# Differential attention: rotating accumulator banks, and another order of work where two units join

**Profiler page.** How to read it: one execution, slowest core, us unless ns; L and a number is a source line. 1 busy time by engine, 2 the same in 40 slices (tenths; PEclk the granted TensorE clock), 3 DMA queues, 4 the chain that set the end, 5 groups by cost and what they waited for, 6 DMA issues and landing times.

```text
span 2002.5 us, 36775 instructions; the slowest of 8 cores (1987.2 to 2002.5 us)
## 1 busy us (share of the span) xinstructions
PE 1867.7 (93%) x13169; PEld 945.1 (47%) x13308; DVE 970.6 (48%) x1541; ACT 1091.4 (55%) x1612; POOL 317.4 (16%) x425
## 2 busy tenths in 40 slices
PE   1798999999999988999999999999999998899999
PEld 1244666444444455444444366654444444544444
DVE  1685555733124378533248745564322436864311
ACT  2677999532017687632038799964311768963200
POOL 1452111000005400000015411100000350000000
PEclk8898999999999989999999999999999998999999
DMA  9687655366338872386355675544834677325451
GB/s 184 136 163 159 117 100 97 60 123 121 73 63 150 181 230 78 61 149 107 67 90 127 175 136 100 105 84 83 144 69 85 116 178 215 110 43 95 79 121 43
DMA packets 61449, 231.20 MB, mean 115 GB/s; under 512 B 18144, under 2 KB 18272, under 8 KB 42848
## 3 DMA queue, kind: packets, MB, share of 16 engines
q0 software_dynamic: 35504, 160.53, 46.4%
q1 hardware_dynamic: 25776, 68.32, 9.8%
HBM read 346.36 MB, written 37.75 MB: 192 GB/s over the span
## 4 chain that ended last, share of the span: by engine, by line
PE 70%; ACT 12%; DMA 8%; issue 6%; DVE 3%; POOL 0%; ACTq 0%; DVEq 0%; SPq 0%; another core or an unknown queue 0%; POOLq 0%
PE ps L930 22%; PE ps L916 22%; ACT work L1015 7%; PE ps L722 6%; PE ps L904 6%; PE ps L785 4%; PE ps L729 3%; DMA nk<-work 3%; DMA nv<-vst 2%; PE ps L767 2%; DMA slab<-w_qk 2%; PE ps L690 1%; DMA slab<-w_ada 1%; ACT work L1033 1%; PE ps L872 1%
## 5 line engine op out<-in xcount | busy, mean ns | idle before, releaser
L916 PE MATMUL ps<-hT,slab 128*128 128x512 bf16 x2002 | 443.6, 379 | 5.3 <-ACT hT L974 2.8
L930 PE MATMUL ps<-work,slab 128*128 128x512 bf16 x2005 | 440.6, 379 | 2.3
L1015 ACT ACTIVATE work<-ps 128x1024 bf16<-128x1024 f32 x320 | 304.8, 1024 | 24.5 <-PE ps L767 24.3
L930 PEld LDWEIGHTS ps<-work,slab 128*128 128x128 bf16 x2048 | 200.4, 98 | 241.6
L916 PEld LDWEIGHTS ps<-hT,slab 128*128 128x128 bf16 x2048 | 199.4, 98 | 242.6 <-issue 4.6
L722 PE MATMUL ps<-hT,slab 128*128 128x512 bf16 x1004 | 244.8, 385 | 17.6 <-DMA slab<-w_qk 10.2
L785 PE MATMUL ps<-work 128*128 128x129 bf16 x2560 | 205.0, 222 | 1.9 <-issue 0.8
L1248 DVE SCALAR_TENSOR_TENSOR xT_sb<-ps,modT,xT_sb 128x512 f32<-128x512 f32 x64 | 48.0, 751 | 303.9 <-PE ps L930 303.9
L785 PEld LDWEIGHTS ps<-work 128*128 128x128 bf16 x2560 | 148.4, 98 | 74.6 <-issue 67.5
L963 ACT ACTIVATE sqs<-xT_sb 128x512 bf16<-128x512 f32 x70 | 43.4, 628 | 239.5 <-DVE xT_sb L1248 225.9
L722 PEld LDWEIGHTS ps<-hT,slab 128*128 128x128 bf16 x1024 | 100.6, 99 | 140.9 <-issue 26.8
(11 more groups left out here) (136 smaller groups left out, 2156.0 us busy)
## 6 DMA issues: line engine op xcount, KB each, us to landing
slab<-w_fc POOLq DMA_DIRECT2D x64, 1024.0 KB, 8.7
slab<-w_ada POOLq DMA_DIRECT2D x48, 1024.0 KB, 9.4
slab<-w_qk POOLq DMA_DIRECT2D x16, 1024.0 KB, 10.7
nk<-work SPq DMA_DIRECT2D x64, 256.0 KB, 4.4
nv<-vst SPq DMA_DIRECT2D x64, 256.0 KB, 4.0
tabs<-bias SPq DMA_DIRECT2D x16, 896.0 KB, 6.3
hT<-bias SPq DMA_DIRECT2D x16, 896.0 KB, 5.1
slab<-w_v POOLq DMA_DIRECT2D x8, 1024.0 KB, 10.1
```

What stands on the lines that cost most here:

```text
L916: ins = e.matmul(bank(n % 4), slab(it)[:, kc * 512 + (f % 4) * 128:kc * 512 + (f % 4) * 128 + 128], h3[:, kc, half(hf)], start=kc == 0, st ...
L930: ins = e.matmul(bank(g % 4), slab(it)[:, kc * 128:(kc + 1) * 128], h1T[:, kc, half(hf)], start=kc == 0, stop=kc == 31)
L1015: e.activation(out=PT[(n % 160 + 4) % 6], in_=ps[:, 1024 * (n % 2):1024 * (n % 2) + 1024], func=AF.Exp, scale=0.125)._wait_ge(sd_mm, n + 1 ...
```

**Old kernel.**

| | before |
|---|---|
| median of 3 runs | 2001.59 us (1999.08 to 2145.84) |
| the profiled execution: its own time, its span | 2004.07 us, 2002.5 us |
| cores, span | 1987.2 to 2002.5 us |
| TensorE busy | 1867.7 us (93%) |
| ScalarE busy | 1091.4 us (55%) |
| VectorE busy | 970.6 us (48%) |
| exponentials of the score tiles (L1015) | 320, 304.8 us, mean 1024 ns |
| value matmuls (L785) | 2560, 205.0 us |
| score matmuls (L767) from own keys | 512, 101.6 us |

**Computes.**

```python
def modulation(cond, w_ada_l, b_ada_l):
    m = (jax.nn.silu(cond) @ w_ada_l + b_ada_l)[:, None, :]
    return jnp.split(m, 6, axis=-1)

def diff_attend(q, k, v, lam, lambda_init, g_sub):
    B, Tq = q.shape[0], q.shape[1]
    s = jnp.einsum('bqhmd,bkhmd->bhmqk', q, k).astype(jnp.float32) * (DIFF_DK ** -0.5)
    p = jax.nn.softmax(s, axis=-1)
    a = p[:, :, 0] - lam * p[:, :, 1]
    o = jnp.einsum('bhqk,bkhe->bqhe', a.astype(v.dtype), v)
    o = rms_norm(o, g_sub) * (1.0 - lambda_init)
    return o.reshape(B, Tq, DIFF_HEADS * DIFF_DV)
```

**Change tried.** The 8 accumulators lie in three of the four banks 4 to 7, and the three rotate by one bank from unit to unit, so that one bank of a new unit was not an accumulator of the unit before. The transpose goes through the unit's third accumulator bank, and the modulation matmuls of this stage write into four columns behind the accumulators of its second bank; their sum with the bias is made by VectorE between the second and third copy of the unit's end. The value matmuls of tile 0 are cut into three parts (3, 3 and 2 matmuls): one score tile stands behind the first part, and the first half of the modulation matmuls (`adh`), formerly behind tile 2, behind the second. The small logarithm and exponential (part 2) stand behind tile 5 instead of tile 4.

```diff
--- before.py
+++ after.py
@@ -107,14 +107,20 @@
     out = [("ds", l) + tiles[0], ("ds", l) + tiles[1]]
     ahead = 2
     for n, (u, kb) in enumerate(tiles):
-        while ahead < min(len(tiles), n + (4 if kb == 0 else 3)):
+        while ahead < min(len(tiles), n + 3):
             out.append(("ds", l) + tiles[ahead])
             ahead += 1
-        out.append(("dv", l, u, kb))
-        if u > 0 and kb in (2, 4, 8):
-            out.append(("de", l, u - 1, {2: 1, 4: 2, 8: 3}[kb]))
-        if kb in (2, 4):
-            out.append(("adh" if kb == 2 else "ada",) + ada[u])
+        if kb == 0:
+            out.append(("dv", l, u, kb, 0))
+            if u > 0:
+                out.append(("ds", l) + tiles[ahead])
+                ahead += 1
+            out += [("dv", l, u, kb, 1), ("adh",) + ada[u]]
+        out.append(("dv", l, u, kb, 2) if kb == 0 else ("dv", l, u, kb))
+        if u > 0 and kb in (2, 5, 8):
+            out.append(("de", l, u - 1, {2: 1, 5: 2, 8: 3}[kb]))
+        if kb == 4:
+            out.append(("ada",) + ada[u])
         if kb == 9:
             out.append(("de", l, u, 0))
     return out, [[("de", l, 15, 1)], [], [("de", l, 15, 2)], [], [("de", l, 15, 3)]]
@@ -329,11 +335,15 @@
 
         return 16 * l + F2_ORDER.index((m, hf))
 
+    ada_of = {(l, u): it for l in (0, 2) for u, it in enumerate(
+        [k for k in order[at["ds", l, 0, 0]:at["o", l, 0, 0]] if k[0] == "ada"])}
+    ada_unit = {it[1:]: u for (l, u), it in ada_of.items()}
+
     def diff_nth(it):
 
         return nth[it] - 32 * (it[1] // 2)
 
-    ada_before = {it: count("ada", it) for it in order if it[0] in ("modd", "qk", "qn", "v", "de")}
+    ada_before = {it: count("ada", it) for it in order if it[0] in ("modd", "qk", "qn", "v")}
     ot_before = {it: sum(1 for k in order[:at[it]] if k[0] == "de" and k[3] == 3) for it in order if it[0] == "adh"}
     CONST_POOL = 16 * 3
 
@@ -463,14 +473,25 @@
         def bank(b):
             return ps[:, b * 512:(b + 1) * 512]
 
-        def acc_d(a):
-
-            return ps[:, (4 + a // 3) * 512 + (a % 3) * 130:(4 + a // 3) * 512 + (a % 3) * 130 + 129]
-
-        def accs_d(b):
-
-            na = (3, 3, 2)[b]
-            return ps[:, (4 + b) * 512:(4 + b) * 512 + na * 130].rearrange("p (a n) -> p a n", n=130)[:, :, 0:129]
+        def unit_bank(u, j):
+
+            return 4 + (3 * u + j) % 4
+
+        def acc_d(u, a):
+
+            o0 = unit_bank(u, a // 3) * 512 + (a % 3) * 130
+            return ps[:, o0:o0 + 129]
+
+        def accs_d(u, j):
+
+            na = (3, 3, 2)[j]
+            o0 = unit_bank(u, j) * 512
+            return ps[:, o0:o0 + na * 130].rearrange("p (a n) -> p a n", n=130)[:, :, 0:129]
+
+        def ada_out(it):
+
+            o0 = unit_bank(ada_unit[it[1:]], 1) * 512 + 400 if it[1:] in ada_unit else 3584
+            return ps[:, o0:o0 + 4]
 
         def acc_n(a):
 
@@ -681,15 +702,16 @@
                         if n == 0:
                             e.wait_ge(scb_ok, 1)
                             e.wait_ge(lam_e, 1)
-                        else:
+                        elif it[1:] not in ada_unit:
                             e.wait_ge(ada_ok, n)
-                        if ot_before[it]:
-                            e.wait_ge(ot_d, ot_before[it])
+                            if ot_before[it]:
+                                e.wait_ge(ot_d, ot_before[it])
                     for m in (0, 1) if kind == "adh" else (2, 3):
                         for kc in range(8):
-                            ins = e.matmul(ps[:, 3584 + m:3585 + m],
+                            ins = e.matmul(ada_out(it)[:, m:m + 1],
                                            slab(it)[:, kc * 512 + m * 128:kc * 512 + (m + 1) * 128],
-                                           scb[:, kc:kc + 1], start=kc == 0, stop=kc == 7)
+                                           scb[:, kc:kc + 1], start=kc == 0 and it[1:] not in ada_unit, stop=kc == 7,
+                                           skip_group_check=True)
                     if kind == "ada":
                         ins.then_inc(ada_mm, 1)
                 elif kind == "nsq":
@@ -767,34 +789,40 @@
                         ins = e.matmul(bank(2 * (n % 2) + m), keys, qO[rows, c, half(hq)], start=True, stop=True)
                     ins.then_inc(sd_mm, 1)
                 elif kind == "dv":
-                    l, u, kb = it[1:]
+                    l, u, kb = it[1:4]
                     c, hq = u // 2, u % 2
                     U = 16 * (l // 2) + u
-                    if n % 160 in (0, 80):
+                    n = 10 * U + kb
+                    if n % 160 in (0, 80) and it[4] == 0:
                         e.wait_ge(v_bf, 16 * l + 8 + n % 160 // 10)
                         e.wait_ge(ones_ok, l + 1)
                         e.wait_ge(q_ln, 32 * (l + 1))
                         e.wait_ge(q_t2, 32 * (l // 2 + 1))
                     e.wait_ge(ex_d, n + 1)
-                    for a in range(8):
+                    for a in ((0, 1, 2), (3, 4, 5), (6, 7))[it[4]] if kb == 0 else range(8):
                         qb, m = a // 2, a % 2
+                        if kb == 0 and a == 0 and U >= 2:
+                            e.wait_ge(ot_d, U - 1)
                         if kb == 0 and a % 3 == 0 and U >= 1:
-                            e.wait_ge(ed_c, 3 * (U - 1) + a // 3 + 1)
+                            e.wait_ge(ed_c, 3 * (U - 1) + a // 3)
+                        if kb == 0 and a == 6 and u > 0:
+                            e.wait_ge(ada_ok, nth[ada_of[l, u - 1]] + 1)
                         own = kb < 8 and kb // 2 == (4 * hq + qb) // 2
                         V = V1d if own else Vsd
-                        ins = e.matmul(acc_d(a), PT[(n % 160 + 4) % 6][:, m * 512 + qb * 128:m * 512 + (qb + 1) * 128],
+                        ins = e.matmul(acc_d(u, a), PT[(n % 160 + 4) % 6][:, m * 512 + qb * 128:m * 512 + (qb + 1) * 128],
                                        V[:, kb, c, 0:129], start=kb == 0 and a % 3 == 0, stop=kb == 9,
                                        skip_group_check=True)
-                    ins.then_inc(av_d, 1)
+                    if kb > 0 or it[4] == 2:
+                        ins.then_inc(av_d, 1)
                 elif kind == "de" and it[3] == 3:
                     l, u = it[1:3]
                     U = 16 * (l // 2) + u
                     if U >= 1:
                         e.wait_ge(ot_d, U)
-                    e.wait_ge(ada_ok, ada_before[it])
                     e.wait_ge(ed_on, U + 1)
+                    t0 = unit_bank(u, 2) * 512
                     for qb in range(4):
-                        ins = e.matmul(ps[:, 7 * 512 + qb * 128:7 * 512 + (qb + 1) * 128],
+                        ins = e.matmul(ps[:, t0 + qb * 128:t0 + (qb + 1) * 128],
                                        twb[U % 2][:, qb * 128:(qb + 1) * 128], identb[:], start=True, stop=True)
                     ins.then_inc(ed_tr, 1)
                 elif kind == "ns":
@@ -1051,6 +1079,13 @@
 
         @block.vector
         def dve_program(e):
+            def mod_add(it):
+
+                l, s = it[1:]
+                e.tensor_tensor(out=modT[:, l, 4 * s:4 * s + 4], in0=ada_out(it),
+                                in1=badaT[:, 48 * l + 4 * s:48 * l + 4 * s + 4], op=ALU.add) \
+                    ._wait_ge(ada_mm, nth[it] + 1).then_inc(ada_ok, 1)
+
             e.wait_ge(const_sp, 16)
             e.memset(onesf[:], 1.0).then_inc(lam_p, 1)
             e.memset(onesb[:], 1.0).then_inc(ones_set, 1)
@@ -1073,12 +1108,8 @@
             e.wait_ge(small_ok, 5)
             for it in order:
                 kind, n = it[0], nth[it]
-                if kind == "ada":
-                    l, s = it[1:]
-                    b = 7
-                    e.tensor_tensor(out=modT[:, l, 4 * s:4 * s + 4], in0=ps[:, b * 512:b * 512 + 4],
-                                    in1=badaT[:, 48 * l + 4 * s:48 * l + 4 * s + 4], op=ALU.add) \
-                        ._wait_ge(ada_mm, n + 1).then_inc(ada_ok, 1)
+                if kind == "ada" and it[1:] not in ada_unit:
+                    mod_add(it)
                 elif kind == "modd":
                     l, w = it[1:]
                     e.wait_ge(ada_ok, ada_before[it])
@@ -1166,9 +1197,10 @@
                         if U >= 2:
                             e.wait_ge(ed_on, U - 1)
                         e.wait_ge(av_d, 10 * (U + 1))
-                        e.tensor_copy(out=osb[:, 0:3, 0:129], in_=accs_d(0)).then_inc(ed_c, 1)
-                        e.tensor_copy(out=osb[:, 3:6, 0:129], in_=accs_d(1)).then_inc(ed_c, 1)
-                        e.tensor_copy(out=osb[:, 6:8, 0:129], in_=accs_d(2)).then_inc(ed_c, 1)
+                        e.tensor_copy(out=osb[:, 0:3, 0:129], in_=accs_d(u, 0)).then_inc(ed_c, 1)
+                        e.tensor_copy(out=osb[:, 3:6, 0:129], in_=accs_d(u, 1)).then_inc(ed_c, 1)
+                        mod_add(ada_of[l, u])
```

(3 more changed lines are left out.)

**Effect.** The kernel needs nearly the same time, 0.22% less.

The changed kernel took 1996.14 us (median of 19 runs) beside 2002.46 us for the kernel before (19 runs); the ratio is 0.9978, 95% interval 0.997 to 0.9987, that is 2.6 to 6.0 us. Some runs of both kernels had one die at a lower clock; they stand in the medians and are left out of the ratio, so the ratio, 4.4 us, is the better measure of the gain than the 6.3 us between the medians. In the profiled execution the span is 1994.6 us, the median core went from 1993.3 to 1987.6 us, and the granted clock in the stage is 1.00 as before.

The account below looks back on a forecast made before the run. TensorE and ScalarE nearly full in the stages; TensorE's 6.3 us idle of 160 caps the gain at 13 us. Half, 0.2 us over 32 units, gives 2001.6 - 6 = 1995.5 us; 8 in 10 between 1989 and 2002.

Parts of the forecast that it names:

- The size of the stage and the limit: Two differential-attention stages: 32 units of 10.42 us, 333 us; TensorE's idle time allows 0.41 us a unit, 13 us at most.
- half of the limit: Gain taken in the two differential-attention stages: 0.2 us a unit, 32 x 0.2 = 6 us.
- Its waits a unit: Over about 15.4 units, ScalarE lost 0.68 us a unit and TensorE 0.33 us a unit on ScalarE.
- Filling the wait for ScalarE: At each joint, three value matmuls start without a copy and fill the second score pair's 0.33 us wait.
- The modulation matmuls in the rest of the copies' time: At the joint, first modulation matmuls fill the rest of the copy's time instead of preceding a later score tile; unsized.
- The alternation: One more change between score and value matmuls a unit, against the gain; weight loads lose 0.23 us each, partly hidden.
- the return: Waits for ScalarE come back elsewhere in the unit, as the logarithm and exponential still take their turn; no size.
- The way to the other side: Alternation costs its full 0.23 us, ScalarE starves over 0.38 us behind the joint; 0.15 us more a unit, 2006 us.

**Why the prediction was right, and what it had not seen.**

**The main cause.** A unit of ten score tiles takes 10.18 instead of 10.39 us, because two waits of TensorE at the joint of two units are filled with work that stood elsewhere. TensorE had waited 0.33 us for ScalarE ahead of the second score tile; three value matmuls now stand there. With that and the modulation half at its old place the joint, from the score tile ahead of it to the one behind it, takes 2.13 instead of 2.35 us. The first 16 modulation matmuls then fill a wait of 0.18 us inside the block of value matmuls: with them the joint takes 2.33 us, so they cost 0.20 us there, and 0.38 us at the place they left. Of the 0.40 us saved, 0.20 us came back further on, where a score tile waits behind ScalarE's small logarithm and exponential. Everything else in the unit is nearly the same (5.90 and 5.89 us). Over the 30 whole units of both stages the median core went from 312.2 to 305.6 us; the whole kernel is at 0.9978 of its time (0.997 to 0.9987).

**No piece does it alone.** With the rotating banks alone a unit took 10.42 us, with the new order alone on fixed banks 10.60 us, with the late logarithm alone 10.59 us. With the change complete but for one piece it took 10.37 us (logarithm at its old place), 10.36 us (modulation half at its old place) and 10.49 us (both score tiles ahead of the values). So each missing piece costs 0.18 to 0.31 us of a gain of 0.21 us.

**The size of the stage and the limit: right, the size in part by luck.** The prediction put 32 units at 333 us and allowed only idle time of TensorE to go, 0.41 us a unit. TensorE's idle time in 160 us fell from 6.3 to 3.4 us. It took half of the limit, 0.2 us a unit, and the measured 0.21 us a unit met that. But the half was chosen and not worked out: the measured value is the difference of 0.40 us saved and 0.20 us given back, and the prediction had sized neither. The 6 us it expected is at the upper end of the measured 2.6 to 6.0 us (32 times 0.2 us is 6.4 us, which it wrote as 6), so that 1995.5 us came so near to 1996.14 us is luck too. Its waits a unit are a little low, as 155 us hold 14.9 units and not 15.4: 0.70 us for ScalarE and 0.34 us for TensorE.

**Filling the wait for ScalarE: right.** The prediction said that three value matmuls would fill the 0.33 us for which the second score tile waits. With that tile put back ahead of the values the wait is 0.36 us and ScalarE starves for 0.70 us; in the changed kernel TensorE's waits on ScalarE ahead of scores fell from 5.0 to 0.2 us in 155 us.

**The modulation matmuls in the rest of the copies' time: right.** With the modulation half at its old place, the last part of the split block loads its weights 0.15 us after the end of the modulation's sum on VectorE, which it waits for, and stands still for 0.18 us; with the modulation matmuls in the joint this time is used. The rotation is what allows the order: without it the first value matmuls wait 0.49 us for the first copy. By itself it saves nothing (10.42 us a unit). With the banks alone the last two accumulators no longer wait for the third copy, yet the median joint is no shorter (2.38 us), and a gap of 0.15 us stands ahead of them although what they wait for had ended 0.49 us earlier. What makes that gap is open. The Trainium skill (Perfetto Trace Analysis, Identifying Dependency Chains) notes that an instruction which waits for several engines may have separate semaphore instructions put ahead of it. The profile here does not show such instructions, but the last section shows a joint with four more waits, all long satisfied, and a longer gap.

**The alternation: it came, its price was not measured.** The kernel has one more change between scores and values a unit: 152 instead of 134 gaps of the weight loads in 155 us, 0.23 us each as before. Score matmuls use 64 rows of the array and value matmuls 128. The Trainium skill (TensorEngine Tiling (Array Packing), Key Properties) says that changing the tiling mode drains TensorE. The trace fits that in that the 0.23 us gap stands ahead of the value weights behind every score tile and not inside the 8 matmuls of one tile; but the score matmuls (0.39 us a tile) still run during it, so how much of it is a drain is not shown. The distance over the joint, 2.33 us, holds its cost already.

**The logarithm and exponential: the return was named, the effect of their place was not seen.** The prediction said that waits for ScalarE would come back elsewhere in the unit, as these two small instructions still take their turn. That is the 0.20 us that came back. But it gave this wait no size, and gave the move of the pair from behind tile 4 to behind tile 5 no effect at all, while their place is worth as much as the whole gain, with a sign that depends on the rest. In the old order, behind tile 4, they sat in a hole of 0.20 us that the second modulation half leaves on ScalarE; moved alone they cost 0.20 us a unit. In the new order ScalarE gets there earlier, and behind tile 4 they stand idle for 0.36 us until VectorE's sum of squares is ready, which costs 0.19 us a unit; behind tile 5 the sum is there.

**The way to the other side did not come.** The prediction's way to a longer time was that ScalarE starves longer behind the joint. Its wait there fell from 0.38 to 0.31 us, 0.02 us of it because the score tile comes sooner; it would have grown to 0.61 us on fixed banks.

**What to carry to other kernels.**

Where two engines are each over 90% busy and feed each other through two buffers, cut a unit of the timeline into the distances between the starts of one repeated instruction and compare these: eight kernels here differed in three distances, and the rest of the unit was the same within 0.05 us. Work that must be done anyway is cheapest in a gap that a wait leaves open (0.20 instead of 0.38 us here), but then look at what the earlier engine meets next: a tiny instruction in a strict order whose input is not ready (0.36 us here) can take nearly all of it back. The pieces of such a change can't be valued one at a time from the kernel before: the banks alone, the order alone and the late logarithm alone each gained nothing or lost.

**What was not expected of the hardware.**

Semaphore waits that are long satisfied still cost TensorE time. In every kernel here the first value matmuls of a layer's ninth unit stand behind four more waits than those of its neighbours (`n % 160 in (0, 80)`). Three of the four ask for counts that the layer's first unit had already asked for, and the fourth for values whose conversion on GpSimd had ended at 181.3 us in the changed kernel. The gap of the weight loads at that joint, in the changed kernel, the kernel before and the one with the banks alone:

```profile
264.11 0.18 PEld L812 LDWEIGHTS ps<-work 128*128 128x128 bf16 x3 [0.48 <-issue]
```

```profile
268.66 0.93 PEld L785 LDWEIGHTS ps<-work 128*128 128x128 bf16 x16 [0.53 <-issue]
```

```profile
260.63 0.47 PEld L808 LDWEIGHTS ps<-work 128*128 128x128 bf16 x6 [0.64 <-issue]
```

In the changed kernel it is 0.47 to 0.48 us on all 8 cores and in both layers, beside 0.23 us at nearly all other joints, and the distance of the units there is 10.27 to 10.29 instead of 10.18 us. With the banks alone it is 0.64 to 0.70 us and the distance 10.80 to 10.83 instead of 10.42 us. With the order alone this joint has the 0.76 us of all the others, as there the true wait for the first copy covers the four. The profile puts 0.21 us of the gap in the changed kernel down to ScalarE, but the exponential that these matmuls need had started at 262.21 us and takes 1.02 us. No run takes the four waits out, so their price stands on this comparison of joints, which differ in nothing else in the program's text. Whether the gap of 0.15 us between the parts of a split block has the same cause is not shown.
